# Last layer of a three-layer block: norm products on VectorE, bias tables and weight copies on ScalarE, another spacing of the heads

**Profiler page.** One profiled execution on the slowest core, in us unless ns is written; L12 is line 12 of the kernel. 1 busy time (PEld: TensorE's weight loads), 2 busy tenths in 40 slices (PEclk: granted clock), 3 DMA queues, 4 the chain that ended last, 5 costly groups with the idle time before them and its releaser, 6 DMA issues. The chain is left out here.

```text
span 939.2 us, 14751 instructions
## 1 busy us (share of the span) xinstructions
PE 913.2 (97%) x4792; PEld 753.0 (80%) x4792; DVE 657.3 (70%) x1145; ACT 496.3 (53%) x980; POOL 159.5 (17%) x213
## 2 busy tenths in 40 slices
PE   8999999999999999999999999999999999999987
PEld 7778788888888878787888888888787787787766
DVE  5668656666666688565567666666968877878885
ACT  6655546454544464555465454444656555556562
POOL 1310200000000020345210000000460701602511
PEclk9999999999999999999999999999999999999999
DMA  9644024655555547200336555555464454354421
GB/s 367 208 150 162 4 92 144 213 184 197 180 193 187 191 144 246 91 1 2 109 139 210 193 180 193 187 197 181 139 218 136 136 180 155 135 179 154 139 68 46
DMA packets 40516, 146.27 MB, mean 156 GB/s; under 512 B 4497, under 2 KB 4753, under 8 KB 40465
## 3 DMA queue, kind: packets, MB, share of 16 engines
q1 hardware_dynamic: 40176, 145.43, 45.9%
q10 hardware_dynamic: 288, 0.17, 0.1%
HBM read 144.54 MB, written 1.05 MB: 155 GB/s over the span
## 5 line engine op out<-in xcount | busy, mean ns | idle before, releaser
L433 DVE TENSOR_TENSOR wl<-raw,wh 128x1024 fp32r<-128x1024 f32 x270 | 341.9, 1269 | 142.4 <-ACT wh L428 138.1
L428 ACT ACTIVATE wh<-raw 128x1024 fp32r<-128x1024 f32 x270 | 284.9, 1057 | 179.2 <-PE acc L346 171.9
L344 PE MATMUL acc<-wh,xhl 128*128 128x512 f32 (+2 forms) x552 | 222.3, 403 | 4.1 <-DVE xhl L461 2.5
L346 PE MATMUL acc<-wh,xhl 128*128 128x512 f32 (+2 forms) x552 | 213.2, 386 | 0.0
L345 PE MATMUL acc<-wl,xhl 128*128 128x512 f32 (+2 forms) x552 | 212.6, 385 | 0.0
L344 PEld LDWEIGHTS acc<-wh,xhl 128*128 128x128 f32 x552 | 103.7, 188 | 30.4 <-issue 10.2
L346 PEld LDWEIGHTS acc<-wh,xhl 128*128 128x128 f32 x552 | 103.6, 188 | 21.4
L345 PEld LDWEIGHTS acc<-wl,xhl 128*128 128x128 f32 x552 | 104.0, 188 | 18.7 <-issue 1.0
L344 PE MATMUL acc<-wh,hh 128*128 128x512 f32 x256 | 100.9, 394 | 0.0
L345 PE MATMUL acc<-wl,hh 128*128 128x512 f32 x256 | 100.4, 392 | 0.0
L346 PE MATMUL acc<-wh,hl 128*128 128x512 f32 x256 | 100.1, 391 | 0.0
(11 more groups left out here) (307 smaller groups left out, 1250.2 us busy)
## 6 DMA issues: line engine op xcount, KB each, us to landing
raw<-stream SPq DMA_DIRECT2D x270, 512.0 KB, 3.3
h<-x SPq DMA_DIRECT2D x2, 512.0 KB, 4.4
out<-h SPq DMA_DIRECT2D x4, 256.0 KB, 2.1
row<-rows SPq DMA_DIRECT2D x1, 700.0 KB, 11.9
probs<-sel SPq DMA_DIRECT2D x1, 512.0 KB, 10.7
cst<-consts SPq DMA_DIRECT2D x1, 507.0 KB, 9.9
col<-cols ACTq DMA_DIRECT2D x1, 106.5 KB, 5.2
cst<-consts ACTq DMA_DIRECT2D x1, 64.0 KB, 4.0
```

What stands on the lines that cost most here:

```text
L344: nc.tensor.matmul(out_, ah, bh, start=start, stop=False, skip_group_check=True)
L346: return nc.tensor.matmul(out_, al, bh, start=False, stop=stop_, skip_group_check=True)
L428: nc.scalar.activation(wh[:, u % SPLIT, :], raw[:, u % RAW, :], ACT.Copy).then_inc(w_hi, 1)
L433: nc.vector.tensor_tensor(wl[:, u % SPLIT, :], raw[:, u % RAW, :], wh[:, u % SPLIT, :].bitcast(F32), ALU.subtract).then_inc(w_lo, 1)
```

**Starting point.**

| what | value |
| --- | --- |
| time, median of 3 (lowest to highest) | 942.12 us (942.02 to 942.15) |
| the profiled execution, its time / its span | 941.39 us / 939.2 us |
| busy in the span: TensorE, VectorE, ScalarE, GpSimd | 913.2, 657.3, 496.3, 159.5 us |
| granted TensorE clock, mean | 0.999 |
| last layer, 670 to 939 us: TensorE, VectorE, ScalarE, GpSimd busy | 255.2, 208.2, 146.0, 82.1 us |
| TensorE not busy, 715 to 730 and 730 to 745 us (step 1) | 0.52 and 1.46 us |
| the same, 790 to 805 and 805 to 820 us (step 2) | 0.83 and 1.15 us |
| the same, 850 to 865 and 865 to 880 us (step 3) | 0.43 and 1.52 us |
| the same, 895 to 910, 910 to 925 and 925 to 939 us (the last attention and the end) | 2.85, 1.10 and 3.74 us |

**Computes.**

```python
def diff_attention_layer(x, ...):
    h = rms_norm_2(x, norm_g)
    q, k, v, z = jnp.split(h @ w_in, 4, axis=-1)
    q = rms_norm_2(q.reshape(b, s, DA_HEADS, 2, DA_HEAD), q_norm_g) * (DA_HEAD ** -0.5)
    k = rms_norm_2(k.reshape(b, s, DA_HEADS, 2, DA_HEAD), k_norm_g)
    v = v.reshape(b, s, DA_HEADS, DA_VDIM)
    ...
    for blk in range(s // Q_BLOCK):
        scores = jnp.einsum('bqhmd,bkhmd->bhmqk', qb, kb, ...)
        bias = jnp.where(dist >= 0, -slopes[:, None, None] * dist, -jnp.inf)
        probs = jax.nn.softmax(scores + bias[None, :, None], axis=-1)
        weights = probs[:, :, 0] - lam * probs[:, :, 1]
        outs.append(jnp.einsum('bhqk,bkhe->bqhe', weights.astype(v.dtype), vb))
    o = jnp.concatenate(outs, axis=1)
    o = rms_norm_2(o, head_norm_g) * (1.0 - lam_0)
    o = o.reshape(b, s, BRANCH) * jax.nn.silu(z)
    return x + o @ w_out
```

**Change tried.**

- The product of q and k with their norm factors goes from GpSimd to VectorE (`l_normalise`, at units 7 and 11); the power stays on GpSimd.
- The bias tables go from GpSimd to ScalarE (`l_table_of`), and the copy of the turned weights from VectorE to ScalarE (`l_copy`).
- For steps 0 to 2 the scores stand at units 0, 2, 5, 7 (0, 2, 4, 6 for step 2) in place of 0, 2, 4, 6, the mixes at 6, 8, 11, 13 (6, 8, 10, 12), and the turns of the outputs at 9, 11, 13, 15 (8, 10, 12, 14) in place of 10, 12, 13, 15. The gate goes behind VectorE's split, one unit earlier.
- The turns of q and k stand at units 10 and 13 (9 and 11 in the last step), and the evacuation of v at 14 (13 in the last step).

```diff
+        def score_at(s):
+            return (0, 2, 4, 6) if s == FAST - 1 else (0, 2, 5, 7)
+        def mix_at(s):
+            return (6, 8, 10, 12) if s == FAST - 1 else (6, 8, 11, 13)
+        def o_turn_at(s):
+            return (8, 10, 12, 14) if s == FAST - 1 else (9, 11, 13, 15)
         def z_turn_at(s):
-            return (9, 13) if s == 0 else (9, 11)
+            return (9, 11) if s == FAST else (10, 13)
-        def o_turn_at(s):
-            return (10, 12, 13, 15)
...
 # TensorE, attend
-                    if u == 2 * hd:
+                    if u == score_at(s)[hd]:
                         l_scores(s, hd)
-                    if u == 2 * hd + 5:
+                    if u == mix_at(s)[hd] - 1:
                         l_turn_weights(s, hd)
-                    if u == 2 * hd + 6:
+                    if u == mix_at(s)[hd]:
                         l_mix(s, hd)
...
 # ScalarE
+            def l_table_of(s, hd):
+                if 2 * hd + 8 * s > 2:
+                    act.wait_ge(masked, 8 * s + 2 * hd - 2)
+                c = C_SLOPE + HPS * s + hd
+                s_.activation(tab(hd), dist, ACT.Copy, scale=cst[:, c:c + 1]).then_inc(l_table, 1)
+            def l_copy(s, hd):
+                n = HPS * s + hd + 1
+                act.wait_ge(l_w_turned, n)
+                if n > 2:
+                    act.wait_ge(l_pv_done, n - 2)
+                s_.activation(pt[:, hd % 2, :], ptp[:, 0:KEYS], ACT.Copy).then_inc(l_w_out, 1)
...
             def attend(s, u):
                 for hd in range(HPS):
+                    if u == mix_at(s)[hd]:
+                        l_copy(s, hd)
-                    if u == 2 * hd + 2:
+                    if u == score_at(s)[hd] + 2:
                         l_exponentials(s, hd)
-                    if u == 2 * hd + 7:
+                    if u == mix_at(s)[hd] + 1:
                         l_squares(s, hd)
...
+                if u in (3, 5):
+                    l_table_of(s, 2 + (u == 5))
             def attend_fast(u):
+                if u in (15, 17, 19):
+                    l_copy(FAST, (15, 17, 19).index(u))
...
+                if u in (9, 10, 14, 16):
+                    l_table_of(FAST, (9, 10, 14, 16).index(u))
             def project(s, u):
-                if u in (3, 7, 13, 15):
+                at_ = (3, 7, 13 if s == FAST else 14, 15)
+                if u in at_:
...
+                if s < FAST and u in (12, 14):
+                    l_table_of(s, u // 2 - 6)
...
 # GpSimd: the products of norm() and all of table() are gone
-                v = heads_of(Y[:, :, j * GW:(j + 1) * GW], 8)
-                g.tensor_tensor(v, v, qrs3[:, :, heads].unsqueeze(3).broadcast_to([P, T, 8, HD]),
-                                ALU.mult).then_inc(l_normed, 1)
-                g.tensor_tensor(tab(hd), dist, cst[:, c:c + 1].broadcast_to([P, KEYS]), ALU.mult).then_inc(l_table, 1)
...
 # VectorE
-                v_.tensor_copy(pt[:, hd % 2, :], ptp[:, 0:KEYS]).then_inc(l_w_out, 1)
+            def l_normalise(s, j):
+                dve.wait_ge(l_rsqrt, 4 * s + 2 * j + 2)
+                v = heads_of(Y[:, :, j * GW:(j + 1) * GW], 8)
+                v_.tensor_tensor(v, v, qrs3[:, :, 8 * j:8 * j + 8].unsqueeze(3).broadcast_to([P, T, 8, HD]),
+                                 ALU.mult).then_inc(l_normed, 1)
...
-                    if u == 2 * hd + 1:
+                    if u == score_at(s)[hd] + 1:
                         l_peaks(s, hd)
-                    if u == 2 * hd + 3:
+                    if u == score_at(s)[hd] + 3:
                         l_combine(s, hd)
+            def attend_late(s, u):
-                    if u == 2 * hd + 8:
+                    if u == mix_at(s)[hd] + 1:
                         l_gated(s, hd)
...
             def project(s, u):
+                if u in (7, 11):
+                    l_normalise(s, u // 4 - 1)
...
                     split(l_unit(s) + u + LEAD)
+                    attend_late(s - 1, u)
                     project(s, u)
```

More of the change, by code:

```diff
@@ L1622, in project @@
             def project(s, u):
-                if u in (3, 7, 13, 15):
-                    j = (3, 7, 13, 15).index(u)
+                at_ = (3, 7, 13 if s == FAST else 14, 15)
+                if u in at_:
+                    j = at_.index(u)
                     if s > 0 and j == 2:
@@ L1660, in _ @@
             split(UNITS - 1)
+            l_copy(FAST, 3)
             l_squares(FAST, 2)
@@ L1783, in norm @@
                                 ALU.pow).then_inc(l_rsqrt, 1)
-                pool.wait_ge(l_rsqrt, n + 2)
-                v = heads_of(Y[:, :, j * GW:(j + 1) * GW], 8)
-                g.tensor_tensor(v, v, qrs3[:, :, heads].unsqueeze(3).broadcast_to([P, T, 8, HD]),
-                                ALU.mult).then_inc(l_normed, 1)
[L1789 to L1794, removed]
-                g.tensor_tensor(tab(hd), dist, cst[:, c:c + 1].broadcast_to([P, KEYS]), ALU.mult).then_inc(l_table, 1)
             def rsqrt(s, hd):
@@ L1807, in _ @@
             norm(0, 1)
-            table(0, 0)
-            table(0, 1)
             for s in range(1, STEPS):
                 p = s - 1
-                table(p, 2)
-                table(p, 3)
                 norm(s, 0)
@@ L1817, in _ @@
                 norm(s, 1)
-                table(s, 0)
                 rsqrt(p, 2)
-                table(s, 1)
                 rsqrt(p, 3)
-            table(FAST, 2)
-            table(FAST, 3)
             for hd in range(HPS):
@@ L2331, in attend @@
                 for hd in range(HPS):
-                    if u == 2 * hd + 6:
-                        l_copy(s, hd)
-                for hd in range(HPS):
-                    if u == 2 * hd + 1:
+                    if u == score_at(s)[hd] + 1:
                         l_peaks(s, hd)
                 for hd in range(HPS):
-                    if u == 2 * hd + 3:
+                    if u == score_at(s)[hd] + 3:
                         l_combine(s, hd)
+            def attend_late(s, u):
                 for hd in range(HPS):
-                    if u == 2 * hd + 8:
+                    if u == mix_at(s)[hd] + 1:
                         l_gated(s, hd)
             def attend_fast(u):
-                if u in (15, 17, 19):
-                    l_copy(FAST, (15, 17, 19).index(u))
                 if u in (13, 15, 17, 18):
@@ L2406, in _ @@
             l_output_low(FAST, 1)
-            l_copy(FAST, 3)
             l_gated(FAST, 2)
```

**Effect.** Change in run time: +0.26%.

| | before | after |
| --- | --- | --- |
| time, median of 14 runs each (lowest to highest) | 942.03 us (940.73 to 942.37) | 944.15 us (941.65 to 947.34) |
| ratio after / before, 95% interval | | 1.0026 (1.0019 to 1.0033) |
| profiled execution, time / span | 941.39 / 939.2 us | 947.34 / 945.5 us |
| granted TensorE clock, mean | 0.999 | 0.992 |

The kernel became slower, by about 2 us, and its runs spread: with the mean granted clock they go from 941.65 us at 1.0 to 947.34 us at 0.992. Only two of the fourteen had the full clock, 941.65 and 941.82 us. The profiled one is the slowest of them, so its low clock is more than the usual.

What follows compares the result with a forecast made beforehand. TensorE sets the time in the last layer's steps, and only its stops can be won. 942.1 minus 5.5 for the stops of steps 1 to 3, with the last step unchanged, gives 936.6 us, within 933.5 to 940.5.

Steps and rivals of the forecast that it cites:

- TensorE's two stops in each of the steps 1 to 3: Before the first and second head's mix, 0.94 and 1.86 us; nearly gone after the change, minus 5.5 us in all.
- cross-check: The 6.4 us to be won in steps 1 to 3, of which the table of busy time by stretch has 6.0 us.
- Both stops are released by VectorE's copy of the turned weights: Before the first two heads' mixes in steps 1 to 3, TensorE's waits of 0.94 and 1.86 us end with that copy.
- The copy is late since GpSimd's products stretch VectorE: In VectorE's queue, GpSimd's products slow a combine from 0.75 to 2.44 us and a split from 1.22 to 1.86 us.
- The last step stays at no change: Last step: turns wait for weights, 2.66 us at longest; less stretching helps, ScalarE's added copies and tables hurt; no change.
- The late second norm product before its turn: Small new stops, such as at this product on VectorE, were put at nothing beyond rounding.
- The strongest way to the other side: Last step's ScalarE additions delay exponentials and splits; late norm product stops TensorE 1.5 us every step; 944 us; slower 0.09.

**Why the prediction was wrong.**

**Main cause.** The change won about what was forecast in the steps before the last, and lost more than that in the last step, by the order of two queues: the weight copies stood too far ahead in ScalarE's, the second norm product too far back in VectorE's. TensorE was 5.4 us ahead at unit 11 of the last step and 6.2 us behind at the final additions (VectorE's last rows begin at 934.03 us before, 940.25 us after). Between them lie new stops of 2.5, 2.1 and 1.3 us, 5.9 us in all, and in that execution, the slowest of fourteen, a halved clock at three stops, 6.8 us by the missing shares of the granted clock; some of that falls within the stops, so the two cover the 11.6 us. With the last step's weight copies back on VectorE the kernel took 940.51 us, with them still on ScalarE but behind its split and the outputs 940.21 us, and with the second norm product also moved to the head of its unit 938.82 us (this with the copies on VectorE), against 944.15 us of the changed kernel and about 942.3 us of the kernel before. So two placements cost some 5 us (944.15 less 938.82).

Point by point:

- *TensorE's two stops in each of the steps 1 to 3, before the mixes of the first and the second head, go: minus 5.5 us.* Right in size, 5.4 us by the trace, but in part by luck. The stops did go, yet in steps 1 and 2 a new one of 1.1 us came (a turn of weights waits for the low part of an output in the same bank), so these two steps brought 1.2 us each in place of 2.1; step 3 brought 2.2 us, and 0.7 us was there before step 1, for which the forecast had no term. (Its cross-check, 6.0 us in the table of busy time, adds up to 5.9.)
- *Both stops are released by VectorE's copy of the turned weights.* Right for the first only, 0.52 us. The second, 1.46 us, was ended by the gate, which reads the bank that the mix writes and stands behind the copy in VectorE's queue. The old kernel with nothing but the copies of steps 0 to 2 on ScalarE took 937.94 us, 4.4 us less; in it the first stop was gone and the second still 0.96 us, which is shorter by the place of one copy in the queue (0.5 us).
- *The copy is late since GpSimd's products stretch VectorE.* Wrong for the first stop, which comes before GpSimd's product starts. For the second the rows bear it out, though no run tested it alone. In the kernel before, VectorE had no idle time from the stretched combine (732.57 us, 2.44 us in place of 0.75) to the gate:

```profile
734.94 1.21 DVE L433 TENSOR_TENSOR wl<-raw,wh 128x1024 fp32r<-128x1024 f32 x1
736.08 0.74 DVE L489 TENSOR_SCALAR Y<-acc,st 128x512 f32<-128x512 f32 x1
736.74 0.54 DVE L2306 COPY pt<-ptp 128x384 f32<-128x384 f32 x1
737.20 0.59 DVE L2314 SCALAR_TENSOR_TENSOR o_tok<-misc,sml,Y 128x128 f32<-128x128 f32 x2
737.94 0.91 PE L419 MATMUL misc<-Y,pt 128*128 128x128 f32 x6 [1.46 <-DVE o_tok L2314]
```

  With the norm products alone moved to VectorE the stretching of 1.7 us left this queue and a product of 1.2 us (1.13 us to the next start) came into it, and the second stop fell by 0.56 us, to 0.90 us: the difference of the two. That kernel still took 945.34 us, 3.0 us more than the kernel before, as its second product came too late for the turn of q and k in three steps (1.6 us each). The Trainium skill, GPSIMD Engine Reference, section Specifications, says that GpSimd shares its SBUF interfaces with VectorE, with contention where a VectorE instruction has two SBUF inputs. The trace agrees: the stretched combine and the stretched split (1.86 us in place of 1.22) both read two SBUF tensors.
- *The last step stays at no change, since less stretching helps it as much as the copies and tables queued in ScalarE hurt it.* This step failed, and it was the largest miss. The operations were weighed by their length, 0.6 us each (measured: copies 0.49, tables 0.61 us), and not by what each waits for. At unit 19 and behind the last split a copy on ScalarE waits for a turn of TensorE that comes late (2.29 and 4.34 us idle); squares, high parts and splits that were ready stood behind it, and TensorE stopped for 1.3 and 2.1 us. Moving these copies further back in the same queue removed both stops and gave 940.21 us, so the load was not the cause.
- *The late second norm product before its turn costs nothing beyond rounding.* Failed as well. It was seen and priced at zero without a reason. In the last step the turn stays at unit 11 while the product stands at unit 11 behind a split and a gate that waits for GpSimd: 2.53 us. TensorE came there 5.4 us earlier than before, GpSimd's power on which the product waits (2.91 us long) only 2.5 us earlier (start at 877.18 in place of 879.65 us). With the product at the head of its unit 1.62 us of stop was left. A gain upstream makes a deadline earlier for every engine downstream.
- *The clock was left out.* The forecast put no cost on stops beyond their length, and the longest stop in the last layer of the kernel before, 2.26 us, had kept the full clock there. In the trace after, the granted clock was 0.50 from the stop before 908 us on, and 0.55 and 0.59 in the lowest stretches of 3 us behind the stops before 883 and 930 us: the lower of the two levels, 1.2 in place of 2.4 GHz, for most of these stretches. By the missing shares the three cost about 1.7, 3.4 and 1.7 us. Two of fourteen runs had a mean clock of 1.0 and took 941.65 and 941.82 us; the kernel before took 941.0 to 941.5 us in its runs at 0.999 or more that stood beside the experiments. So at the full clock the change is worth about half a microsecond to the worse, by two runs only; the low clock, longer and in more of the runs than before, makes the rest of the 2 us.
- *The strongest way to the other side, 944 us,* was named with the two mechanisms that came about: ScalarE's copies in the last step, and the late product. That its time fits to the microsecond is luck: the product's stop came in one step (2.53 us) and not in all (1.5 us each), since the turns of the other steps had been moved to unit 13, and the low clock, which it leaves out, came in their place. The chance given to a slower kernel, 0.09, was far too low: the loss stood in the order of the queues, where it could be read.

What remains open: which of the tables on ScalarE, the spacing of the heads and the gate's new place bring anything, and what the stretching costs by itself. The changed kernel with both placements mended (938.82 us) was not faster than the old kernel with three steps' copies moved (937.94 us), so all the rest of the change together brought no gain that shows; the tables, the spacing and the gate were not tried alone.

**What to carry to other kernels.**

When an operation moves to another engine's queue, price what it waits for and what then stands behind it, not its length: the same four copies of 0.5 us cost 4 us at the head of ScalarE's units, and further back in that queue no more than on VectorE (940.21 against 940.51 us). A gain upstream brings every later deadline forward, so look for producers that do not move as far (here GpSimd's power ahead of a turn of q and k), in the last stage above all, where nothing is left to hide a stop. A wait is put down to the last of its releasers, so read the releaser of the matmul itself, and follow that engine's queue back to its last idle time: a slow operation far ahead in an unbroken queue delays all behind it. Move one thing at a time: of this change the copies of three steps alone were worth minus 4.4 us, the norm products alone plus 3.0 us.

**What the runs showed of the hardware.**

The clock's answer to a stop varied between executions. In the kernel before, a stop of 2.26 us before 908.85 us kept the full clock; in the kernel after, at the same turn of weights, the granted clock was 0.50 behind a stop of 2.63 us. The changed kernel with its second norm product moved had stops of 2.64 and 2.07 us at the places where the changed kernel had 2.63 and 2.08 us, and kept a granted clock of 1.00 from 882 to 936 us in its profiled execution. Over fourteen runs of the changed kernel the mean clock went from 0.992 to 1.0, and the time from 947.34 to 941.65 us.

The rows of TensorE show the two paces behind the stop of 2.08 us (timeline, kernel after): starts 0.23 us apart, then 0.43 us, then 0.23 us again.

```profile
930.84 0.45 PE L346 MATMUL acc<-wh,xhl 128*128 128x512 f32 x1
931.08 0.63 PE L344 MATMUL acc<-wh,xhl 128*128 128x512 f32 x1
931.51 0.63 PE L345 MATMUL acc<-wl,xhl 128*128 128x512 f32 x1
...
934.72 0.40 PE L346 MATMUL acc<-wh,xhl 128*128 128x512 f32 x1
934.95 0.39 PE L344 MATMUL acc<-wh,xhl 128*128 128x512 f32 x1
```

Here the low pace began 0.8 us after TensorE had taken up work again at 930.30 us; after the stop before 907.96 us it was there from the first turn (0.90 us for three matmuls, against 0.55 us for such a turn in the kernel before). The Trainium skill, TensorE: Matmul & The Clock Gate, section What's actually happening, has the clock at one of two levels, the lower one the default that activity lifts; the granted 0.50 and 1.00 of the rows agree.

VectorE beside GpSimd: under a GpSimd product of 128x1024 (1.91 us) VectorE's pair of 0.75 us took 2.44 us, and an operation of 0.22 us took 1.87 us; under a table of 128x384 (0.83 us) a split of 1.22 us took 1.86 us. GpSimd's own power of 128x16 took 2.91 to 3.99 us.
